# A hybrid layer on one core: the first 128 tokens' expert choice of two heads moved ahead of the second 128 tokens' norm, and the order of units in the first block

**Profile.** The page is one execution under the profiler, slowest core; times in us unless marked ns, Lnnn a source line. Parts: engine busy times, 40 slices in busy tenths (PEclk is TensorE's granted clock), DMA queues, the critical chain, the costliest instruction groups (busy, mean ns, idle before and its releaser), DMA issues.

```text
span 3513.2 us, 37430 instructions
## 1 busy us (share of the span) xinstructions
PE 2457.0 (70%) x12248; PEld 1520.8 (43%) x12248; DVE 2091.0 (60%) x4939; ACT 664.9 (19%) x1669; POOL 2201.4 (63%) x2093
## 2 busy tenths in 40 slices
PE   8889994677987976777878977677887720233354
PEld 6686872444745644445535645333644400000010
DVE  5133899885568876544459776555456679644400
ACT  3231421332013213311013223311001000000000
POOL 1000577677657775677656766777767757777773
PEclk9889996888989988868988999866988955555578
DMA  5223899999999999999999999999999999999997
GB/s 173 90 90 139 309 409 359 346 398 392 414 390 383 409 411 361 375 388 386 414 410 372 409 412 401 385 372 366 414 411 410 409 410 409 409 409 409 409 410 318
DMA packets 345654, 1281.48 MB, mean 365 GB/s; under 512 B 38514, under 2 KB 45786, under 8 KB 339440
## 3 DMA queue, kind: packets, MB, share of 16 engines
q0 software_dynamic: 294912, 1073.87, 77.8%
q1 hardware_dynamic: 42436, 195.25, 14.5%
q10 hardware_dynamic: 8112, 9.96, 0.8%
HBM read 1268.91 MB, written 10.03 MB: 364 GB/s over the span
## 4 chain that ended last, share of the span: by engine, by line
DMA 26%; PE 25%; DVE 16%; POOL 14%; issue 13%; DVEq 3%; ACT 3%; ACTq 0%; POOLq 0%; SPq 0%
DMA ring<-in_ev,idxT 14%; PE banks L1614 8%; DVE ring L1302 8%; POOL ring L850 7%; DMA ring<-in_eu,eidx 6%; POOL ring L836 6%; PE banks L1603 5%; DMA arena<-in_ev,idxT 4%; PE banks L1624 4%; PE banks L1904 3%; DMA arena<-in_eu,eidx 1%; PE banks L1665 1%; PE banks L1816 1%; POOL arena L850 1%; PE banks L1746 1%
## 5 line engine op out<-in xcount | busy, mean ns | idle before, releaser
L836 POOL DMA_INDIRECT ring<-in_eu,eidx x948 | 1039.5, 1096 | 814.5 <-DVE eidx L1573 379.6
L850 POOL DMA_INDIRECT ring<-in_ev,idxT x902 | 964.6, 1069 | 386.2 <-issue 248.6
L1603 PE MATMUL banks<-ring,wide 128*32 128x512 f32 x3608 | 625.8, 781 | 492.9 <-DMA ring<-in_ev,idxT 431.0
L1302 DVE CUSTOM_DVE_ANT_0 ring<-ring,h_cur 128x1024 f32<-128x1024 f32 x650 | 762.9, 1221 | 109.1 <-DMA ring<-in_eu,eidx 108.2
L1614 PE MATMUL banks<-arena,wslot 128*128 128x256 f32 (+2 forms) x3280 | 740.8, 384 | 21.6 <-DMA wslot<-in_w_pq 9.4
L1614 PEld LDWEIGHTS banks<-arena,wslot 128*128 128x128 f32 (+1 forms) x3280 | 619.4, 192 | 167.1 <-issue 60.4
L1603 PEld LDWEIGHTS banks<-ring,wide 128*32 128x32 f32 x3608 | 120.1, 129 | 819.9 <-DMA ring<-in_ev,idxT 406.3
L1302 DVE CUSTOM_DVE_ANT_0 ring<-ring,banks 128x1024 f32<-128x1024 f32 x298 | 356.5, 1218 | 121.1 <-DMA ring<-in_eu,eidx 116.8
L1624 PE MATMUL banks<-arena 128*128 128x128 f32 x1408 | 213.1, 309 | 42.1 <-ACT arena L1027 26.1
L1624 PEld LDWEIGHTS banks<-arena 128*128 128x128 f32 x1408 | 199.7, 220 | 77.5 <-ACT arena L1027 33.4
L1603 PE MATMUL banks<-arena,wide 128*32 128x512 f32 x488 | 126.6, 847 | 101.0 <-DMA ring<-in_ev,idxT 52.6
(11 more groups left out here) (306 smaller groups left out, 2754.7 us busy)
## 6 DMA issues: line engine op xcount, KB each, us to landing
wslot<-in_w_pq SPq DMA_DIRECT2D x64, 576.0 KB, 9.2
wslot<-in_w_mix SPq DMA_DIRECT2D x24, 1536.0 KB, 10.3
wslot<-in_w_qkv SPq DMA_DIRECT2D x48, 512.0 KB, 6.7
wslot<-in_w_fqk SPq DMA_DIRECT2D x32, 512.0 KB, 7.1
ring<-in_eu,eidx POOLq DMA_INDIRECT x948, 13.3
ring<-in_ev,idxT POOLq DMA_INDIRECT x902, 13.9
wslot<-in_w_out SPq DMA_DIRECT2D x7, 2048.0 KB, 11.8
wslot<-in_w_z SPq DMA_DIRECT2D x16, 512.0 KB, 7.1
```

What stands on the lines that cost most here:

```text
L836: pool.indirect_dma_start(out=place(UPOS[k]), out_offset=None, in_=eu, in_offset=bass.IndirectOffsetOnAxis(ap=eidx[:, n % (2 * TT), c // T ...
L850: pool.indirect_dma_start(out=place(VPOS[k]), out_offset=None, in_=ev, in_offset=bass.IndirectOffsetOnAxis(ap=idxT[:, n % (2 * TT), t:t + ...
L1302: dve.tensor_tensor_reduce(out=row, in0=row, in1=hp[0] if held else h_cur[:, n % 3, :] if n < NT - TT else hp[n % 2], scale=1.0, scalar=0. ...
L1603: last = pe.matmul(BY[k][32 * j:32 * j + 32, :], wide32[:, at:at + 32], place(VPOS[4 * q + j])[:, k * 512:(k + 1) * 512], start=(m == 0), ...
```

**Timings so far.**

| | us |
|---|---|
| median of 3 runs | 3504.92 (3502.24 to 3509.1) |
| the profiled execution | 3514.96, its span 3513.2 |
| VectorE busy | 2091.0 (60%) |
| TensorE busy | 2457.0 (70%) |
| GpSimd busy | 2201.4 (63%) |
| gathered rows | 1073.87 MB, 77.8% of the span of 16 DMA engines |
| last w_o product of the second tile, on the chain that ended last | 344.85, taking 6.88 |
| second tile's norm on VectorE, from the last sum to the end | 351.76 to 356.73 |
| selection of head 0 of the first tile on VectorE | 357.00 to 367.79 |
| first gather issued | 368.08 |
| gate rows of the second block on VectorE (sv) | 376.98 to 389.46 |

**Reference program.**

```python
proj = h @ w_in
y_a  = gated_delta_net(conv_silu(q, k, v), z, a, b) @ w_out_gdn    # chunked, a state carried along
y_b  = forgetting_attention(fq, fk, fv, ff) @ w_out_fox            # causal, 8 heads
mix  = sigmoid(gate_a) * y_a + sigmoid(gate_b) * y_b
h    = LayerNorm(alpha * h + mix @ w_o)
# PEER: per token 8 heads, each choosing 16 of 16384 experts
q      = h @ peer_wq                                  # (token, head, 2, 128)
scores = q . keys                                     # two lists of 128 per head
top 16 of each list -> their pair sums -> best 16     # "selection" of one head
act    = gelu(h . u[expert]) * softmax(best)          # a gathered row of 1024 each
h      = LayerNorm(alpha * h + sum(act * v[expert]))  # another gathered row each
```

**Patch.**

- The first tile's scores of heads 0 and 1 (half_head) are computed directly behind its norm; its selections of heads 0 and 1 follow at once. Then come, interleaved, the second tile's last w_o product and norm, its scores of heads 0 and 1, and the second block's sm and sv units.
- The score matrices of head 0 are loaded into four ring places (keys0) during the first block; gathers into place 13 and place 17 of the order wait for the buffers lent there.
- sv is cut into three units; in the first block they stand behind convolutions 1, 4 and 7.
- In the delta rule's first level of the first block the copy of Tm goes ahead of the scaled values; no other unit stands between o and what follows for the first chunk.
- Attention's keys of the first two head pairs are loaded before the values; the first input block comes in two halves; the second block's input is loaded at the sixth mix unit and no longer at ot; the first w_o product waits for the last mix only at its last slice.
- Dots of one head are spread over all units up to the next selection (gap), not over 7.

```diff
-PROJECT = ([("sm", 0), ("sv", 0)] + [("conv", c) for c in range(13)] + [("z", 0), ("z", 1), ("rT", 0)]
+PROJECT = ([("sm", 0)] + [("sv", k) for k in range(3)] + [("conv", c) for c in range(13)] + [("z", 0), ("z", 1), ("rT", 0)]
            + [("fqk", c) for c in range(8)] + [("fv", 0), ("fv", 1)])
...
-FIRST = [("mix", i) for i in range(8)] + [("wo", 0), ("wo", 2), ("wo", 1), ("ln", 0), ("wo", 3), ("fst", 0), ("ln", 1)]
+WO_FIRST = [0, 2, 1, 3]
+FIRST = [("mix", i) for i in range(8)] + [("wo", i) for i in WO_FIRST[:3]] + [("ln", 0), ("fst", 0), ("fst", 1)]
+
+SECOND_TILE = [(0, ("wo", WO_FIRST[3])), (1, ("sm", 0)), (0, ("ln", 1)), (1, ("sv", 0)), (0, ("fst", 2)), (1, ("sv", 1)),
+               (0, ("fst", 3)), (1, ("sv", 2)), (0, ("fst", 4))]
 PASSES = [[u for i in range(PH * k, PH * k + PH) for u in (("top", 2 * i), ("top", 2 * i + 1), ("cand", i), ("sel", i))] + [("idx", k)]
           for k in range(TT)]
 CHOOSE = [u for i in range(PH) for u in (("top", 2 * i), ("top", 2 * i + 1), ("cand", i), ("sel", i))] + [("idx", 0)]
...
-    early = ([("sm", 0)] + [("conv", c) for c in range(6)] + [("sv", 0)] + [("conv", c) for c in range(6, 13)] + [("rT", 0)]
+    early = ([("sm", 0)] + [u for c in range(13) for u in [("conv", c)] + [("sv", c // 3)] * (c in (1, 4, 7))] + [("rT", 0)]
              + [("z", 0), ("nrm", 0), ("z", 1)])
...
-        here, done = beside[done:upto], upto
+        here = beside[done:upto]
+        if (kind, i) == ("o", 0):
+            here = []
+        done += len(here)
...
+        if b == 0:
+
+            units += [(kind, 0, i) for kind, i in choose[:8]] + [(kind, b, i) for b, (kind, i) in SECOND_TILE]
+            choose, after = choose[8:], after[4:]
...
-SHARE = {"sm": 1.0, "sv": 7.0, "nrm": 6.0, "conv": 3.5, "z": 5.0, "rT": 1.5, "fqk": 3.5, "fv": 5.0, "prod": 12.0, "lev": 5.0, "wu": 4.0,
+SHARE = {"sm": 1.0, "sv": 2.4, "nrm": 6.0, "conv": 3.5, "z": 5.0, "rT": 1.5, "fqk": 3.5, "fv": 5.0, "prod": 12.0, "lev": 5.0, "wu": 4.0,
...
+            gap = next(m for m in range(n + 1, len(UNITS)) if UNITS[m][0] in ("sel", "idx")) - n - 1
...
-            want = max(0, ready - TOPK) + round(TOPK * lately / 7) if ready else 0
+            want = max(0, ready - TOPK) + round(TOPK * lately / max(gap, 1)) if ready else 0
...
+        keys0 = [ring[:, 17 + 2 * n:19 + 2 * n, :].rearrange("p a b -> p (a b)")[:, 0:9 * P].rearrange("p (k c) -> p k c", k=9)
+                 for n in range(2)]
...
-        WO = [[B[4:6], B[2:4]]] + [[B[4:6], B[4:6]]] * (NB - 1)
+        WO = [[[B[5], B[4]], B[2:4]]] + [[B[4:6], B[4:6]]] * (NB - 1)
...
-            def fetch_xT(b):
-                sp.dma_start(xTs[b], xT[b]).then_inc(s_xT, 16)
+            def fetch_xT(b, part=slice(0, KB), signal=s_xT):
+                sp.dma_start(xTs[b][:, part, :], xT[b][:, part, :]).then_inc(signal, 16)
...
-                    sp.wait_ge(s_fvst, 32 * (b + 1))
                     if b:
+                        sp.wait_ge(s_fvst, 32 * (b + 1))
                         sp.wait_ge(g["S"], TT * (b + 1))
                         values(b, 0)
                     else:
                         sp.wait_ge(s_rowst, 16)
                         for j in range(2):
                             sp.wait_ge(s_fkst[j], 16 * 2 * (b + 1))
-                        head(b, 0)
+                        for j in range(2):
+                            keys(b, j)
+                        sp.wait_ge(s_fvst, 32 * (b + 1))
+                        for j in range(2):
+                            values(b, j)
                         sp.wait_ge(s_proj, PB)
                         for n in range(4):
                             fetch("mo", n)
-                        head(b, 1)
...
                 sp.wait_ge(s_Oe, MA * (b + 1))
                 sp.wait_ge(g["oT"], TT * (b + 1))
                 sp.dma_start(h1, x[b * T:(b + 1) * T, :].rearrange("(t p) d -> p t d", p=P)).then_inc(s_xn, 16)
+                if b == 0:
+                    for n in range(2):
+                        sp.dma_start(keys0[n], w_pq[n]).then_inc(s_cst, 16)
                 rows_of = P if b == 0 else 1
                 for k in range(2):
                     sp.dma_start(ln1B[0:rows_of, k, :], ln[k:k + 1, :].to_broadcast([rows_of, D])).then_inc(s_xn, 16)
-                if b + 1 < NB:
+                if 0 < b < NB - 1:
                     fetch_xT(b + 1)
 
             def mix(b, i):
                 sp.wait_ge(s_yb[i % 2], 4 * b + i // 2 + 1)
+                if b == 0 and i == 5:
+                    fetch_xT(1)
...
                         for n in range(3):
-                            fetch("pq", n)
+                            fetch("pq", n if b else n + 2)
...
-            fetch_xT(0)
-            for item in range(2):
-                fetch(*PITEMS[item])
+            fetch_xT(0, slice(0, KB // 2), s_xTm)
+            fetch(*PITEMS[0])
+            fetch_xT(0, slice(KB // 2, KB))
+            fetch(*PITEMS[1])
...
             def place_free(p):
 
+                if p == 13:
+                    pool.wait_ge(s_nat, summed_at(0, WO_FIRST[3]))
+                if p == 17:
+                    pool.wait_ge(s_scr, 3)
...
                     act.wait_ge(s_fvst, 32 * (b + 1) if b else 0)
+                    if b == 0:
+                        act.wait_ge(g["t0p"], n + 1)
+                        act.activation(flat(Tm), B[1][:, :], ACT.Copy).then_inc(g["t0"], 1)
                     for h in range(GH):
                         last = act.activation(vb[:, h, :], VT[b][:, h * P:(h + 1) * P], ACT.Copy,
                                               scale=colS[:, BETA0 + h:BETA0 + h + 1])
                     last.then_inc(g["scaled"], 1)
+                    if b:
+                        act.wait_ge(g["t0p"], n + 1)
+                        act.activation(flat(Tm), B[1][:, :], ACT.Copy).then_inc(g["t0"], 1)
                     for h in range(GH):
                         act.activation(kd[:, h, :], KT[b][:, h * P:(h + 1) * P], ACT.Copy, scale=gd[:, h:h + 1])
-                    act.wait_ge(g["t0p"], n + 1)
-                    act.activation(flat(Tm), B[1][:, :], ACT.Copy).then_inc(g["t0"], 1)
                 if b:
...
-            def first_head(tt):
-
+            def half_head(m):
+
+                tt, head = divmod(m, 2)
                 both = B[1][:, :].rearrange("p (a b c) -> p a b c", a=2, b=TT)
-                act.wait_ge(s_pq, tt + 1)
-                act.wait_ge(s_scr, tt)
+                act.wait_ge(s_pq, m + 1)
+                act.wait_ge(s_scr, m)
                 act.activation(qp[:, :, tt * P:(tt + 1) * P], B[0][:, :].rearrange("p (a b) -> p a b", a=2)[:, :, tt * P:(tt + 1) * P],
                                ACT.Copy).then_inc(s_pqe, 1)
-                act.wait_ge(s_scr, tt + 1)
-                act.activation(kept[:, 0, :, :] if tt else sc[:, :, 0, :], both[:, :, tt, :], ACT.Copy).then_inc(s_sce, 1)
+                act.wait_ge(s_scr, m + 1)
+                if m == 1:
+                    act.wait_ge(s_top, 1)
+                act.activation(kept[:, head, :, :] if tt else sc[:, :, 0, :], both[:, :, tt, :], ACT.Copy).then_inc(s_sce, 1)
 
...
             def fst(b, i):
-                first_head(0)
+                if i < 4:
+                    half_head(i)
+                else:
+                    queries(2)
+                    scores(2)
 
             def top(b, n):
                 i, j = divmod(n, 2)
-                if n == 0 and b == 0:
-                    first_head(1)
-                elif n == 0:
+                if n == 0 and b:
                     queries(PH * b)
                     scores(PH * b)
-                elif j and i + 1 < PH:
...
+                if i == 0:
+                    dve.wait_ge(s_proj, projected(b, "sm", 0))
+                    dve.wait_ge(s_rowst, 16 * b)
+                    dve.wait_ge(s_gst, 32 * b)
+                    dve.drain()
+                    dve.tensor_scalar(V, B[4][0:ROWS, 0:T], bias_c[:, :], None, ALU.add)
+                    dve.memset(onesr, 1.0)
+                    dve.drain()
+                    dve.scalar_tensor_tensor(A, V, -1.0, V, ALU.mult, ALU.max).then_inc(s_smE, 1)
+                elif i == 1:
+                    dve.wait_ge(s_smX, b + 1)
+                    dve.tensor_scalar(U, E, 1.0, None, ALU.add).then_inc(s_smU, 1)
+                    dve.drain()
+                    dve.tensor_scalar(A, U, -1.0, None, ALU.add)
...
+                    dve.tensor_tensor(A, A, E, ALU.mult)
+                    dve.drain()
+                else:
+                    dve.wait_ge(s_smL, b + 1)
+                    dve.tensor_tensor(L, L, A, ALU.mult)
+                    dve.drain()
...
             def sm_(b, i):
-                pe.wait_ge(s_xT, 16 * (b + 1))
+                pe.wait_ge(s_xT if b else s_xTm, 16 * (b + 1))
                 arrived(b, "sm", 0)
                 for k in range(2):
-                    pe.wait_ge(s_natev[k], 4 * b)
```

(110 more changed lines are left out.)

46 lines of the change are left out of this document (22 added, 24 removed).

**Forecast.** It took TensorE to bound the kernel up to about 398 us, then VectorE to 620 us with DMA full; about 10 us of idle time closed plus 9 to 10 us of waits gave about 20 us off: 3485 us, range 3469 to 3498.

**After the run.** Change in run time: +0.29%.

The kernel is slower, by 0.29%. The median of 20 runs is 3520.21 us (3507.02 to 3528.92) against 3510.52 us (3501.88 to 3520.98) for 20 runs of the kernel before; the ratio is 1.0029, with a 95% interval of 1.002 to 1.0038. The profiled execution took 3520.65 us with a span of 3518.9 us. That of the kernel before took 3514.96 us, 4 us over its median, so a difference of a few us between two traces can be that of two executions.

What follows compares the result with a forecast made beforehand.

Steps and rivals of the forecast that it cites:

- I expect an earlier start of this stream to shift everything behind it by about the same amount: From the first expert products to the end: DMA stays full, so an earlier start moves all later work about equally.
- Closing waits of TensorE ahead of the merge: First block, before the first tile's selection: giving back most of three TensorE waits, with smaller load waits, about 9 to 10 us.
- the three waits that the change was made against: TensorE in the first block: 4.4 us behind gate rows, 4.1 us for the first level's copy, 3.3 us for attention keys.
- The first selection was to come 6 us earlier by the reordering: First tile's selection on VectorE: without tile 1's 6.9 us last product ahead, it begins about 6 us earlier than 357.00 us.
- The 6.49 us gap ahead of the second selection: VectorE's idle time between the first tile's first two selections, expected to vanish; idle time closed there counted about 10 us.
- About 20 us were to be carried to the end: Whole kernel: about 10 us of VectorE idle time closed plus about 9 to 10 us of earlier waits, kept to the end.
- only put behind: Gate rows and tile 1's norm (about 5 us) are not removed but follow the selections, with head 0's products between.
- The way to the other side that was named: First tile's pass: parked keys hold gathers back, VectorE waits for TensorE, the full stream does not shift; then about 3515 us.

Runs made afterwards that it cites:

- all four kernels with lists of 30 units: The changed kernel (1.0029); it with sel ahead of sm (0.9982); the kernel before with sv in three (1.0043) or two empty units (1.0056) in later lists.
- the three with 28: The changed kernel with sv whole in later lists (0.9983); that with last head's products paced over 7 units (0.9967); the kernel before with sm ahead of sel (1.0031).
- the longer list with the exchange: The kernel before with sv in three units (1.0043), or with two empty units (1.0056), in the lists beside the selections of blocks 1 and 2.

**Why the prediction was wrong.**

The forecast was 3485 us, 20 us less than the kernel before; the kernel took 3520.21 us against 3510.52, 0.29% more. (Below, the 2048 gathers of expert rows are numbered from 0 in their order of issue, and "early", "late" and the offset are against the same gather in the kernel before.)

**The main cause.** Cutting the gate rows (sv) into three units lengthened the list of the next block's projection from 28 to 30 units for every block, and with it moved that list against the selections of blocks 1 and 2, where no gap was to be closed. Above all the integer division that spreads the list then put the next block's sm unit (the projection of its gate rows, on TensorE) ahead of the first sel of those blocks (the unit that ends a head's selection). In block 1 the output sum of a finished tile, which is pinned to a place in the list, so came ahead of the selection that all later gathers wait for. VectorE waited 4.06 us for TensorE there, and GpSimd's idle time ahead of that selection's first gather grew from 11.54 to 18.80 us. Shown in both directions: with these two units alone set back the changed kernel took 3505.51 us and not 3520.21 (0.9982 of the kernel before, 0.9969 to 0.9995), and with these two units alone exchanged in the kernel before it took 3526.77 us against 3514.79 (1.0031, 1.0018 to 1.0044). That it is the place of units and not their work is shown by two units without any instruction: put into those lists of the kernel before, where they turn the same two units round, they made it 3533.66 us against 3512.44.

**The step that failed: "I expect an earlier start of this stream to shift everything behind it by about the same amount".** It took what stands behind the first block to be unchanged, and a full DMA to be what sets its time. Neither held. The list is made by one function for all blocks, and the diff changed its length; I read the three parts of sv for the first block alone. And the DMA share of 0.99, on which "full" rested, is the mean of a stretch of 222 us. It hid the places at which GpSimd starts no gather for 11 to 19 us. The two stretches in which GpSimd waits for block 1's first selection, kernel before and then after (us, busy time of TensorE, its weight loads, VectorE, ScalarE and GpSimd, the granted clock, DMA share, GB/s):

```profile
1035.00:1046.50 11.50, 9.71 (x54) 6.69 (x55) 10.15 (x39) 4.54 (x9) 0.01 (x1) 1.00 0.87 336
```

```profile
1022.50:1041.30 18.80, 13.34 (x85) 7.94 (x89) 13.07 (x46) 5.24 (x13) 0.00 (x0) 1.00 0.63 240
```

In 11.5 us of waiting the gathers that are under way keep the DMA engines at 0.87; in 18.8 us they run out, to 0.63 and 240 GB/s. And the whole of block 1's selections, from gather 400 to gather 576:

```profile
1046.00:1336.00 290.00, 232.12 (x1115) 150.77 (x1113) 232.07 (x678) 74.96 (x202) 205.23 (x177) 0.91 1.01 398
```

```profile
1041.00:1336.00 295.00, 229.25 (x1088) 150.79 (x1080) 228.24 (x672) 70.20 (x192) 207.82 (x176) 0.88 1.00 394
```

Here the share says nearly the same for both, 1.01 and 1.00, though the kernel after needs 6 us more for the same 176 gathers. What a dry place costs in the end can't be read from its length alone: of the 7 us lost at gather 400 the kernel after had won back 4.3 by gather 544, and lost 10.4 by gather 576, a step that all four kernels with lists of 30 units show (6.6 to 10.6 us) and none of the three with 28. Such places are found on the engine that issues the gathers, by what ended its waits. The Trainium skill gives the method in "Perfetto Trace Analysis", section "Optimization Strategy": look for the gaps on the engine that counts, within the regime, and for what blocked it there. This trace agrees: the gap of 18.80 us on GpSimd, ended by VectorE's eidx, leads straight to the unit that was moved.

An early start does carry when the lists stay in place: with sv whole again in the lists of the later blocks the gathers were 15.0 us early at number 400, 11.5 at 1088 and 13.3 at the last, and the kernel took 3506.2 us against 3512.44 (0.9983, 0.997 to 0.9997). So with the main cause away the change is worth 5 to 6 us by the medians, not 20; what else is missing is lost earlier, as told below.

**Terms that were mis-sized, to the good.** Closing waits of TensorE ahead of the merge was put at 9 to 10 us. The first tile's last sum of w_o began 18.3 us earlier, at 318.87 us and no longer at 337.15. The stretches up to these two marks, kernel before and then after (columns as above):

```profile
0.00:337.15 337.15, 292.76 (x1403) 239.31 (x1404) 119.54 (x225) 95.94 (x241) 9.73 (x45) 0.93 0.35 123
```

```profile
0.00:318.87 318.87, 282.66 (x1403) 230.08 (x1404) 119.66 (x225) 97.40 (x242) 9.71 (x45) 0.98 0.38 134
```

TensorE's idle time fell from 44.4 to 36.2 us, by 8.2, which is nearly the forecast. The other 10.1 us are the same 1403 matmuls, busy for 282.66 us and not 292.76, at a mean granted clock of 0.98 of full speed and not 0.93. In the kernel before the clock was at the lower of its two levels (1.2 GHz, 0.50 in the rows) in these stretches among others:

```profile
50.40:53.60 3.20, 3.10 (x7) 2.52 (x8) 2.82 (x9) 0.69 (x2) 0.00 (x0) 0.50 0.42 174
91.30:97.90 6.60, 5.82 (x24) 5.25 (x24) 1.38 (x2) 1.80 (x5) 0.00 (x0) 0.50 0.01 2
149.40:162.80 13.40, 11.49 (x48) 10.67 (x49) 1.40 (x3) 2.69 (x8) 0.00 (x0) 0.50 0.56 187
```

Each begins within a microsecond of the end of one of the three waits that the change was made against: 4.37 us up to 50.50, 3.39 up to 90.58 and 3.31 up to 150.07. With the waits shortened these stretches are gone, and up to 318 us the clock is at 0.50 only for 3.2, 3.2 and 6.6 us, from 85.5, 160.6 and 170.8 us. So a wait cost more than its own length, and the forecast had no term for that; that the sum gained by it was luck. The first selection was to come 6 us earlier by the reordering; it began at 333.29 and not 357.00, so 23.7 us earlier, of which 18.3 were upstream and 5.4 are this term. The 6.49 us gap ahead of the second selection closed, as said.

**A term that was lost on the way.** About 20 us were to be carried to the end. The gain at the first gather was 24.0 us, at the end of the second tile's selections 10.8. That the last head's eight products released at once were the reason was tried and is not shown: paced as before (with sv whole in the later lists) the gathers at that place were 12.4 us early, against 10.6 without it, though the kernel took 3499.5 us against 3510.7 (0.9967, 0.9949 to 0.9984). VectorE then waited 4.2 us for ScalarE at the end of the pass. The trace points to a term that the forecast put at nothing: the second tile's norm was "only put behind" the first two selections. TensorE then waited 12.87 us for that norm and was busy only 35.51 of the 56 us from 342 to 398, and 51.25 before; the second block's first convolution on it began at 408.97 us, before at 393.06; and from 600 to 670 us VectorE waited 7.4 us for TensorE in that block's delta rule, in the kernel before not at all. That this is what the pass lost is argued from the trace, not tried.

**The way to the other side that was named** was the key matrices in the ring and VectorE waiting for TensorE in the first pass, with 3515 us. The time was near, the mechanism was not: from 344 to 384 us GpSimd's longest issue of a gather took 3.34 us and it never stood idle for longer than 0.4 us, and the first tile's gathers were 22 us early in the middle of its pass. In the reordered stretch it was TensorE that waited, 12.87 us for VectorE. The wait of VectorE for TensorE that goes with the main cause stood ahead of the next block's first selection, 680 us later.

**Open.** The timed runs show that the exchange costs; how its cost gets from gather 400 to the end, the traces don't show. One profiled execution of each kernel can't divide it between blocks 1 and 2: with the two units set back, the step at gather 400 was gone, but the offset at gather 576 was 0.1 us as against 0.9, and the lasting difference came at block 2 (2.1 as against 8.4 at gather 1088) and behind it, where in the kernel after no sum stands ahead of the selection and GpSimd's wait didn't grow (2.34 us, before 2.44). With the two units exchanged in the kernel before, an offset of 8.8 us at gather 1088 was even gone by 1280. How much the two extra places cost besides the exchange isn't settled either: in the kernel before, the exchange cost 0.31%, the longer list with the exchange 0.43% and 0.56%, with intervals that overlap; in the changed kernel without the exchange, 30 units and 28 took the same (0.9982 and 0.9983).

**What to carry to other kernels.**

Where one function lays out the units of all stages, compare the whole list before and after a change, not only the part that was meant: here one integer division moved one unit past another 700 us downstream, and by the medians that cost 12 to 15 us, as much as the 12 us of gain that had come that far. Work whose place is pinned by a count of units (an output sum, a paced release) should not be able to come ahead of the unit that others wait for. And a DMA share near 1.00 over a long stretch doesn't say that the stream never runs dry: read the waits of the engine that issues it, one by one. A wait of TensorE, in turn, can be worth more than its length: look at the granted clock behind it.
